# Five places of a two-block transformer reordered: window maxima inside a query unit, a divided sum of squares, weights split ahead of an inversion, rows copied ahead of a swap

**Profiler page.** The page is one execution under the profiler, slowest core; times in us unless marked ns, Lnnn a source line. Parts: engine busy times, 40 slices in busy tenths (PEclk is TensorE's granted clock), DMA queues, the critical chain, the costliest instruction groups (busy, mean ns, idle before and its releaser), DMA issues.

```text
span 2056.1 us, 26641 instructions
## 1 busy us (share of the span) xinstructions
PE 1980.6 (96%) x8972; PEld 1566.9 (76%) x8972; DVE 1416.4 (69%) x2180; ACT 971.7 (47%) x1409; POOL 24.9 (1%) x46
## 2 busy tenths in 40 slices
PE   8999999989999999999999999999998999999997
PEld 7887888877776777766667888888875678888885
DVE  7985443557999765857756888873387568888533
ACT  5666333446777324466664433333364454333321
POOL 0000000001000000000000000000001000000000
PEclk9999999999999999999999999999998999999999
DMA  4210233327999135400002332233341033233332
GB/s 182 82 63 22 92 92 94 100 72 270 357 357 339 49 103 156 120 1 2 1 2 88 89 99 92 92 102 103 104 121 37 3 111 92 94 100 92 102 102 82
DMA packets 65416, 219.06 MB, mean 107 GB/s; under 512 B 9584, under 2 KB 10768, under 8 KB 65200
## 3 DMA queue, kind: packets, MB, share of 16 engines
q1 hardware_dynamic: 60000, 210.77, 31.1%
q10 hardware_dynamic: 5328, 7.15, 1.3%
HBM read 209.04 MB, written 2.10 MB: 103 GB/s over the span
## 4 chain that ended last, share of the span: by engine, by line
PE 80%; DVE 12%; ACT 3%; issue 3%; ACTq 1%; DMA 1%; DVEq 0%; SPq 0%
PE psum L939 56%; PE psum L1349 5%; PE psum L1520 3%; PE psum L1275 2%; PE psum L1322 1%; PE psum L1656 1%; DVE w_lo L2608 1%; PE psum L1503 1%; PE psum L1332 1%; PE psum L1501 1%; PE psum L1103 1%; DVE sig L2852 1%; PE psum L1456 1%; PE psum L1517 1%; ACTq L1870 1%
## 5 line engine op out<-in xcount | busy, mean ns | idle before, releaser
L939 PE MATMUL psum<-x_hi,w_hi 128*128 128x512 f32 (+1 forms) x1344 | 499.1, 382 | 6.8 <-DVE w_lo L2608 5.7
L939 PE MATMUL psum<-x_lo,w_hi 128*128 128x512 f32 (+1 forms) x1344 | 498.7, 382 | 0.0
L939 PE MATMUL psum<-x_hi,w_lo 128*128 128x512 f32 (+1 forms) x1344 | 496.1, 380 | 0.0
L2608 DVE TENSOR_TENSOR w_lo<-raw,w_hi 128x1024 fp32r<-128x1024 f32 x243 | 296.7, 1221 | 189.8 <-ACT w_hi L1755 189.4
L1755 ACT ACTIVATE w_hi<-raw 128x1024 fp32r<-128x1024 f32 x243 | 256.2, 1055 | 199.7 <-DMA raw<-stream 199.0
L939 PEld LDWEIGHTS psum<-x_hi,w_hi 128*128 128x128 f32 x1344 | 247.4, 188 | 62.9 <-DVE w_lo L2608 7.5
L939 PEld LDWEIGHTS psum<-x_lo,w_hi 128*128 128x128 f32 x1344 | 247.1, 188 | 51.8 <-issue 1.4
L939 PEld LDWEIGHTS psum<-x_hi,w_lo 128*128 128x128 f32 x1344 | 247.6, 189 | 50.0
L939 PE MATMUL psum<-hid_hi,w_hi 128*128 128x512 f32 (+1 forms) x688 | 259.2, 384 | 11.7 <-DVE w_lo L2608 11.0
L939 PE MATMUL psum<-hid_lo,w_hi 128*128 128x512 f32 (+1 forms) x688 | 258.5, 384 | 0.0
L939 PE MATMUL psum<-hid_hi,w_lo 128*128 128x512 f32 (+1 forms) x688 | 257.9, 383 | 0.0
(11 more groups left out here) (611 smaller groups left out, 2998.2 us busy)
## 6 DMA issues: line engine op xcount, KB each, us to landing
raw<-stream SPq DMA_DIRECT2D x251, 512.0 KB, 3.5
raw<-experts SPq DMA_DIRECT2D x70, 512.0 KB, 5.2
raw_more<-experts SPq DMA_DIRECT2D x68, 512.0 KB, 5.4
staged<-staged ACTq DMA_DIRECT2D x84, 64.0 KB, 2.9
resid<-x_fm SPq DMA_DIRECT2D x4, 528.0 KB, 6.6
out_fm<-resid SPq DMA_DIRECT2D x4, 512.0 KB, 2.9
consts<-consts_in SPq DMA_DIRECT2D x1, 1373.0 KB, 12.8
kv_pairs<-kv_even_odd ACTq DMA_DIRECT2D x4, 256.0 KB, 4.1
```

Of the source, the lines that this page charges most:

```text
L939: last = pe.matmul(o, wt[:, slot, k * P:(k + 1) * P], m[part], start=start and p == 0, stop=stop and p == 2, skip_group_check=True)
L2608: dve.tensor_tensor(w_lo[:, slot, :], raw[:, slot, :], w_hi[:, slot, :].bitcast(F32), ALU.subtract)\
```

**Old kernel.**

| | before |
|---|---|
| median of 3 runs | 2058.44 us (2056.54 to 2061.67) |
| profiled execution, its own time | 2057.86 us |
| span of the profile | 2056.1 us |
| TensorE busy (matmuls) | 1980.6 us, 96% |
| VectorE busy | 1416.4 us, 69% |
| ScalarE busy | 971.7 us, 47% |
| DMA engines | 107 GB/s on average |

**Task.**

```python
def rms_norm_2(x, g):
    xf = x.astype(jnp.float32)
    y = xf * lax.rsqrt(jnp.mean(xf * xf, axis=-1, keepdims=True) + EPS)
    return (y * g.astype(jnp.float32)).astype(x.dtype)

def nsa_mixer(h, w_in, cmp_pos, cmp_w1, cmp_w2, w_out):
    ...
    q, kc, vc, ks, vs, kw, vw, gl = jnp.split(h @ w_in, split_idx, axis=-1)
    q = rope(q.reshape(b, s, N_HEADS, dh), pos)
    ...
    p_c = jax.nn.softmax(jnp.where(valid, sc, NEG), axis=-1) * valid
    ...
    return out @ w_out

def swa_sink_mixer(h, k, v, w_q, sinks, w_out):
    ...
    q = rope((h @ w_q).reshape(b, s, N_HEADS, HEAD_DIM), jnp.arange(s))
    ...
    sc = jnp.where(mask, sc, NEG)
    mx = jnp.maximum(sc.max(axis=-1, keepdims=True), sink)
    e = jnp.exp(sc - mx)
    p = e / (e.sum(axis=-1, keepdims=True) + jnp.exp(sink - mx))
    o = jnp.einsum('bgrnqk,bnkgd->bnqgrd', p.astype(vv.dtype), vv)
    return o.reshape(b, s, N_HEADS * HEAD_DIM) @ w_out

def second_block(x, ...):
    h = x
    for layer in range(DEPTH_2):
        hn = rms_norm_2(h, norm_attn[layer])
        ...                      # nsa_mixer in layer 0, swa_sink_mixer in layer 1
        h = h + conv_ffn(rms_norm_2(h, norm_ffn[layer]), ...)
    return rms_norm_2(h, final_norm)
```

**Patch.** Five edits. In `ffn` of layer 1 the last projection's two turns are written out instead of looped, the last unit is cut in two, and the first of the two matmul groups of the final norm's sum (over chunks 0 to 6, already added by VectorE) stands between the parts; VectorE adds each chunk's squares one turn earlier. In the sliding-window layer, the maxima of the last query unit's predecessor fill (fills 12 to 15) stand in the middle of the last unit, VectorE reads them earlier, and a low part and the selection table move behind later reads. The low part of unit `kc + 4` stands ahead of the second reciprocal. In `rope_results` the rows of the first maxima are copied ahead of the last unit's high part and swap.

```diff
--- before.py
+++ after.py
@@ -1109,10 +1109,11 @@
                 for c in range(C):
                     unit(n0 + c, (n0 + c) % SLOTS, r0 + c, (r0 + c) % PAIRS, t, src, None if c else ready)
 
-            def gathered_sum(stage, t):
-
-                take_pair(R[stage])
-                for x in range(2):
+            def gathered_sum(stage, t, halves_=range(2)):
+
+                if 0 in halves_:
+                    take_pair(R[stage])
+                for x in halves_:
                     if x == 0:
 
                         pe.wait_ge(sq_added, ADD0[stage] + C - 2)
@@ -1139,14 +1140,27 @@
                     for j in range(4):
                         unit(n0 + i * 4 + j, (n0 + j) % SLOTS, r0 + i * 4 + j, (r0 + j) % PAIRS, T2, x_of(T2), late=True)
                 n0, r0 = U[f"ffn{layer}_out"], R[f"ffn{layer}_out"]
-                with pe.Fori(0, 2) as i:
+
+                def out_units(i, cut=None):
                     for j in range(4):
                         for part in range(3):
-                            m = 3 * j + part
+                            m, chunks = 3 * j + part, range(min(KC, FC - part * KC))
 
                             pe.wait_ge(hid_ready, HID0[f"ffn{layer}"] + min(FC, (part + 1) * KC))
-                            unit(n0 + i * 12 + m, (n0 + m) % SLOTS, r0 + i * 4 + j, (r0 + j) % PAIRS, T2, hidden_of(part),
-                                 chunks=range(min(KC, FC - part * KC)), first=part == 0, last=part == 2, late=True)
+                            at = (n0 + i * 12 + m, (n0 + m) % SLOTS, r0 + i * 4 + j, (r0 + j) % PAIRS, T2)
+                            if m == 11 and cut:
+                                unit(*at, hidden_of(part), chunks=range(cut), first=False, last=False, late=True, marks=False)
+                                gathered_sum("nfin", T2, [0])
+                                unit(*at, lambda k: hidden_of(part)(cut + k), chunks=range(cut, chunks.stop), first=False, last=True, late=True)
+                            else:
+                                unit(*at, hidden_of(part), chunks=chunks, first=part == 0, last=part == 2, late=True)
+
+                if layer == 0:
+                    with pe.Fori(0, 2) as i:
+                        out_units(i)
+                else:
+                    out_units(0)
+                    out_units(1, cut=4)
 
 
             def early_x(k):
@@ -1671,6 +1685,13 @@
                 unit(n, n % SLOTS, R["kv3"] + x, (R["kv3"] + x) % PAIRS, T2, lambda k: (o_hi(k, T2), o_lo(k, T2)), (kv_ready, 0))
             for c in range(QUAD, 2 * QUAD):
                 n, r = U["q3b"] + c - QUAD, later_result(c)
+                if c == 2 * QUAD - 1:
+                    half = KC // 2
+                    unit(n, n % SLOTS, r, r % PAIRS, T2, x_of(T2), chunks=range(half), last=False, marks=False)
+                    for f in range(W_FILLS * (c - QUAD), W_FILLS * (c - QUAD + 1)):
+                        window_maxima(f)
+                    unit(n, n % SLOTS, r, r % PAIRS, T2, lambda k: x_of(T2)(half + k), chunks=range(half, KC), first=False)
+                    break
                 unit(n, n % SLOTS, r, r % PAIRS, T2, x_of(T2))
                 if c == QUAD:
 
@@ -1727,7 +1748,7 @@
                 n, r = U["wo3"] + c, R["wo3"] + c
                 unit(n, n % SLOTS, r, r % PAIRS, T2, lambda k: (o_hi(k, T2), o_lo(k, T2)))
             ffn(1, "nf_1")
-            gathered_sum("nfin", T2)
+            gathered_sum("nfin", T2, [1])
 
 
         @block.scalar
@@ -1869,19 +1890,20 @@
                     to, of = 32 * x, 32 * (x ^ 1)
                     act.dma_start(staged(e + 1, T2)[to:to + 32, :], staged(e, T2)[of:of + 32, :]).then_inc(halves_moved[turn % 2], 16)
 
-            def rope_results(name, n0, count, scale_from, between=None):
+            def rope_results(name, n0, count, scale_from, between):
 
                 r0, e0 = R[name], E0[name]
                 for c in range(count):
                     e = e0 + 2 * c
                     by_unit(n0 + c)
                     stage((r0 + c) % PAIRS, e, e % EV_SLOTS, T2, back=2, scale=SCALE if c >= scale_from else 1.0)
+                    if c == count - 1:
+                        between(c - 1)
+                        between(c)
                     high_weights(n0 + c + AHEAD)
                     swap_halves(e, TURN0[name] + c, r0 + c + 1)
-                    if between and c:
+                    if 0 < c < count - 1:
                         between(c - 1)
-                if between:
-                    between(count - 1)
 
 
             act.wait_ge(x_loaded[0], 32)
@@ -2343,10 +2365,11 @@
                 if c == 8:
                     for half in range(2):
                         max_queries_high(0, half)
+                if c == 11:
+                    for half in range(2):
+                        max_to_rows(0, half)
 
             rope_results("rope2", U["ks"], 12, 4, cmp_keys_or_more)
-            for half in range(2):
-                max_to_rows(0, half)
 
             def exps(p, i):
 
@@ -2676,7 +2699,10 @@
                     dve.wait_ge(lin_free, R[name] + c + 1)
                     h = H[:, c, T1 - t:T1]
                     dve.tensor_tensor(h, h, staged(E0[name] + c, t), ALU.add).then_inc(ev_used, 1)
-                    if c >= 2:
+                    if norm == "nfin":
+                        if 1 <= c < C - 1:
+                            add_squares(c)
+                    elif c >= 2:
                         add_squares(c - 1)
                     if gain:
 
@@ -3253,6 +3279,7 @@
                .then_inc(lin_free, 1)
             dve.wait_ge(lin_free, R["nf1"] + 1)
             dve.tensor_tensor(TS[:, 0, 0:T2], TS[:, 0, 0:T2], root1, ALU.mult).then_inc(act_asked, 1)
+            low_weights(U["kc"] + 1 + AHEAD)
 
             dve.wait_ge(act_done, DONE0["nf1"] + 2)
             then(dve.reciprocal(TS[:, 0, 0:T2], TS[:, 0, 0:T2]))
@@ -3263,7 +3290,7 @@
                 dve.wait_ge(lin_free, R["kc"] + c + 1 if c < 2 else R["vc"] + c - 1)
                 eo = EO[:, c, :, :]
                 dve.tensor_tensor(eo, eo, both.rearrange("p (n a) -> p a n", a=2), ALU.mult).then_inc(scaled, 1)
-                if c:
+                if c > 1:
                     low_weights(U["kc"] + c + AHEAD)
 
             def over_roots(c, r):
@@ -3562,7 +3589,7 @@
             for c in range(QUAD, 2 * QUAD):
                 e = E0["q3b"] + 2 * (c - QUAD)
                 fills = range(W_FILLS * (c - QUAD), W_FILLS * (c - QUAD + 1))
-                if c < 2 * QUAD - 1:
+                if c < 2 * QUAD - 2:
                     by_cosines(c + 1, later_result(c), e)
                     low_weights(U["q3b"] + c - QUAD + AHEAD)
                     if c > QUAD:
@@ -3570,22 +3597,35 @@
                     for f in fills:
                         read_window_maxima(f)
                     rotated_sum(c + 1, e, TURN0["q3b"] + c - QUAD)
-                else:
+                elif c == 2 * QUAD - 2:
                     for f in fills:
                         read_window_maxima(f)
+                    by_cosines(c + 1, later_result(c), e)
+                    for f in range(fills.stop, fills.stop + W_FILLS):
+                        read_window_maxima(f)
                     sinks_in_maxima(0)
+                    rotated_sum(c + 1, e, TURN0["q3b"] + c - QUAD)
+                    window_queries_low(c - 1)
+                    low_weights(U["q3b"] + c - QUAD + AHEAD)
+                else:
                     by_cosines(c + 1, later_result(c), e)
                     rotated_sum(c + 1, e, TURN0["q3b"] + c - QUAD)
                     window_queries_low(c - 1)
                     low_weights(U["q3b"] + c - QUAD + AHEAD)
-            for f in range(W_FILLS * QUAD, W_FILLS * QUAD + 2):
+
+            def window_choice():
+
+                dve.wait_ge(rope_ready, ROPE0["q3b"] + QUAD)
+                for g in range(B_G):
+                    chosen = const("ident")[0:HD, 0:HD].rearrange("p (q z) -> p q z", q=QUADS)[:, :, QUAD * g:QUAD * (g + 1)]
+                    dve.tensor_copy(CHOOSEW[0:HD, :, g, :].rearrange("p (q k) d -> p q k d", q=QUADS), chosen.unsqueeze(3).to_broadcast([HD, QUADS, QUAD, HD]))
+
+            for f in range(W_FILLS * QUAD, 2 * W_FILLS * QUAD):
                 read_window_maxima(f)
-            window_queries_low(2 * QUAD - 1)
-
-            dve.wait_ge(rope_ready, ROPE0["q3b"] + QUAD)
-            for g in range(B_G):
-                chosen = const("ident")[0:HD, 0:HD].rearrange("p (q z) -> p q z", q=QUADS)[:, :, QUAD * g:QUAD * (g + 1)]
-                dve.tensor_copy(CHOOSEW[0:HD, :, g, :].rearrange("p (q k) d -> p q k d", q=QUADS), chosen.unsqueeze(3).to_broadcast([HD, QUADS, QUAD, HD]))
+                if f == W_FILLS * QUAD + 3:
+                    window_queries_low(2 * QUAD - 1)
+                if f == W_FILLS * QUAD + 7:
+                    window_choice()
 
             def window_shares(q, s):
 
@@ -3617,8 +3657,6 @@
```

(2 more changed lines are left out.)

**Estimate beforehand.** The prediction took TensorE (96% busy) to bound the kernel, so only its idle stretches count. Its terms, -6.9 + 2.0 - 1.8 - 0.2 = -6.9 us, gave 2051.5 us, range 2047.0 to 2057.0.

**Effect.** Change in run time: -0.3%.

The changed kernel takes 2052.85 us (median of 7 runs, 2051.84 to 2053.80) against 2058.76 us of the kernel before on the same chip: ratio 0.997, 95% interval 0.996 to 0.998, that is 5.9 us less. The change is clear of the noise, and just under 0.3%.

What follows compares the result with a forecast made beforehand.

Steps and rivals of the forecast that it cites:

- its two parts: First to second block: the 4.29 us stall behind the reciprocal goes, and 2.7 us of half clock behind it.
- Copied rows ahead of the swap: Sparse attention's start: copied rows start 0.5 us sooner, but the last swap 3.2 us later; net +2.0 us.
- the term of the clock: First to second block: clock 0.50 behind the wait, 14 matmuls 0.43 instead of 0.23 us apart, 2.7 us.
- its way to the other side: Stall at 736 moves to the next unit, half clock stays, late swap costs 5 us: 2060 us; chance of slower 0.06.
- The sliding window: Sliding-window layer: maxima negated sooner and the stall behind the moved table gone, together -1.8 us.
- the first term: Sliding window: maxima whole at 1557.5 instead of 1561.4, negation only from 1562.51 to about 1561.6; 0.9 us.
- The second term: Sliding window: TensorE's 0.85 us stall behind the moved selection table goes as well.
- The final norm: Final norm: first sum's 0.86 us into the last unit, 0.7 us addition off the tail, no queueing: -0.2 us.
- the largest term: First to second block: wait and half clock go, VectorE's idle time takes nothing back, -6.9 us.

**Why the prediction came out right, and which of its steps did not.**

**The main cause.** The change saves 5.9 us (ratio 0.997, interval 0.996 to 0.998) because TensorE no longer waits, between the two blocks, for a weight unit's low part that VectorE made only behind a 3.35 us reciprocal. With that one edit in the kernel before, 2051.98 us were measured against 2058.62 us, 6.6 us less; the wait was 4.29 us. The rest is clock. TensorE's granted clock had fallen while it stood: behind the wait the granted clock was 0.50, which is the 1.2 GHz level, until about 746 us, and a matmul of 512 columns started every 0.43 us instead of 0.23. With the wait kept but filled by matmuls whose results nobody reads, the clock stayed at 1.00 (2.4 GHz) and the kernel took 1.7 us less than before (interval 0.6 to 4.1), 2.2 us less by the trace. The prediction had put this at 6.9 us, wait and clock together (its two parts, 4.29 and 2.7 us, make 7.0), and said that VectorE's idle time behind it would let all of it through. Both held: 7.1 us in the changed kernel's trace, 7.6 us with the edit alone, 7.4 and 7.5 us when both are counted from the end of the first weights' loading, which differs from execution to execution.

The Trainium skill, page "TensorE: Matmul & The Clock Gate", section "What's actually happening", says that this is no boost: the throttled state is the default, and TensorE's activity releases it. The traces agree: 0.50 behind 4.29 us of standing, 1.00 with the same 4.3 us filled.

**Copied rows ahead of the swap: the direction was right, the size was half.** In the start of the sparse attention, the rows made of the first maxima are copied ahead of the last query unit's high part and of its swap, the DMAs that exchange its halves. The prediction had this edit as a loss of 2.0 us net: the scores start 0.5 us sooner, but the swap starts 3.2 us later, so VectorE reads the next pair's maxima 2.4 us later, and TensorE, with two banks for them, must wait at its third fill. The chain is in the trace, with smaller sizes. Counted from the last token unit that TensorE turns ahead of the attention, the first score starts 0.1 us sooner than before (95.8 against 95.9 us), the swap 2.4 us later, VectorE's reading 1.3 us later and the third fill 1.1 us later (101.4 against 100.4 us), behind a wait of 1.40 us. But the loss is 4.6 us in the stage from that unit to the sum of squares behind the attention (359.7 us against 355.1), and taking the edit back while keeping the others made the kernel 2.95 us faster (2049.90 against 2052.85 us).

The step that failed is the term of the clock, which the prediction's sum left out here though it had priced it for the wait at 736 us; it stood only in its way to the other side, as a late swap that costs 5 us with its own half clock. TensorE stands twice for the maxima (1.9 and 1.4 us in the changed kernel, 1.5 and 2.0 us before), and about when the scores start its granted clock falls to 0.50 in both kernels. Before, it was full again some 2 us behind the third fill; with the new 1.40 us wait it was full 7 to 8 us later than before. The next turn's scores come 4.0 us later (110.7 against 106.6 us). So 1.1 us is the wait and about 3 us the clock; the last 0.5 us of the stage was not traced. That the new wait is what keeps the clock low is read from the traces of all seven kernels (the two compared and five variants), and no kernel was made for it: counted as above, the clock is full by 102 to 103.5 us in the five that have no wait at the third fill, and by about 110 us in the two that have one (1.40 and 1.09 us).

A second thing in this step: in the changed kernel VectorE's idle time (2.94 us) ends with the late high part, not with the late swap that the prediction named. With the high part put first and the swap left late, the idle time was 3.03 us and ended with the swapped rows, and the stage took 359.9 us. Both are late by about the same amount, and the profile names the one that VectorE meets first in its program. Putting the high part right alone brings nothing; the swap alone was not tried.

**The sliding window: near in sum, one of two terms not kept, the gain unproven by the measured times.** The prediction had -1.8 us from two terms. The first was 0.9 us: the maxima are whole sooner, but ScalarE must first stage the last unit, issue its swap and copy queries before it negates them. The second was a 0.85 us stall of TensorE behind the moved selection table, which was to go. In the trace the stage, from the sum of squares ahead of this layer to a mark in its scores, is 2.1 us shorter (98.98 against 101.08 us), and the negated maxima come right behind those queries (1558.68, with no idle time ahead of them), 1.3 us sooner counted from the stage's start: the first term's mechanism held. TensorE's wait right ahead of the scores grew, from 3.31 to 6.95 us, but a second one of 3.74 us ahead of the turned maxima shrank to 0.22 us; it is the start of the scores that counts, and it came 1.7 us sooner, counted from the stage's start. The second term was not kept in the changed kernel: TensorE waits 0.53 us for VectorE's reading of the next maxima at an earlier fill and 0.30 us at a later one, together as much as before. With the window edits alone no wait above 0.1 us is left there, yet the stage is only 0.1 us shorter than in the changed kernel (98.85 us). The remaining 0.4 us goes with the clock, which was full again 77 us behind the stage's start, and before only 81 us behind it. With these edits alone, though, 2057.84 us were measured against 2058.04 (between 2.3 us less and 1.4 us more), and in the kernel with the high part first the stage kept only 0.3 us of it, where a wait of 1.21 us ahead of the split unit was followed by half a unit at low clock. The kernel with all edits but the copied rows took 2.1 us less than the one with the low part alone, which speaks for the gain without proving it.

**The final norm: predicted -0.2 us, measured 0.0.** The first of the two sums moved into the last unit, which became 0.86 us longer. The tail from the last product to the end of the sum (the wait and the sum's matmuls) went from 4.07 to 3.21 us, which is the same 0.86 us. The prediction took the addition of 0.7 us off the tail, but did not charge the squaring that now stands there alone, nor the 1.14 us that a single sum takes when it starts behind a wait, against 0.86 us behind another matmul. From the sliding window's scores to the end the trace is 0.2 us shorter (460.42 against 460.61 us), but that arises ahead of the last feed-forward (83.05 against 83.21 us), where no edit reaches.

**The sum.** The prediction's -6.9 + 2.0 - 1.8 - 0.2 was -6.9 us, 2051.5 us. The traces' terms are -7.1 + 4.6 - 2.1 - 0.0 = -4.6 us, beside 4.8 us by the spans and 5.9 us by the medians. The forecast was near because the largest term was read rightly; the error in the second was 2.6 us, and the time was 1.4 us above the forecast. That the sum missed by no more is also luck: the terms of the sliding window and of the final norm came out near although a step in each did not hold. Of the way in which it would have ended on the other side, one half came and one did not. The stall did not move to the next unit, whose low part was ready at 741.1 us and which TensorE took without a wait; the late swap did bring its own half clock, for 4.6 us where that way had 5.

**What to carry to other kernels.**

A short piece of work that a bottleneck waits for belongs ahead of a long one on the helper engine, when its inputs are there: here 1.2 us of VectorE ahead of 3.35 us. Price every new or removed wait of TensorE twice, as the wait and as the low clock that it starts or keeps going; a wait of 1.40 us in a stretch that was still at low clock went with a loss of 4 us. And when a copy is moved ahead on ScalarE, look at what it moves back: the DMAs that the same engine issues feed the next reader.

**What the runs showed of the hardware that was not expected.**

The same wait in the same code can be followed by low clock, or not. Behind its 2.1 us wait the final sum took 1.97 us at a granted clock of 1.00 in the kernel before, and 3.11 us at 0.62 with the window edits alone, 3.08 us with the filled wait; the single sum of the kernels that split it took 1.14 us at 1.00, 2.09 us at 0.50 and 1.95 us at 0.55. Within each of the two groups the instructions there are the same. It is worth 1 us at the end of the span, which is most of what the seven kernels differ by from the sliding window's scores to the end.

The Trainium skill, page "TensorE: Matmul & The Clock Gate", section "What's actually happening", calls the number of matmuls at low clock variable from run to run for the same kernel. The traces here fit that in part: the same final sum ran at 1.00 and at 0.62, but in different kernels, each traced once. The times of one kernel fit it too: of the kernel before, 14 of 19 runs took 2056.93 to 2059.75 us at a mean granted clock of 0.986 to 0.989, and the other five 2061.97 to 2063.02 us at 0.985 to 0.986. Such scatter widens the intervals given here.
